# Square roots of two pairs of channel blocks together, a second buffer for the gated product, gate vectors turned by TensorE, another order of the steps

**Profile.** How to read it: one execution, slowest core, us unless ns; L and a number is a source line. 1 busy time by engine, 2 the same in 40 slices (tenths; PEclk the granted TensorE clock), 3 DMA queues, 4 the chain that set the end, 5 groups by cost and what they waited for, 6 DMA issues and landing times.

```text
span 1265.3 us, 16810 instructions; the slowest of 8 cores (1242.1 to 1265.3 us)
## 1 busy us (share of the span) xinstructions
PE 1107.8 (88%) x5256; PEld 506.0 (40%) x5256; DVE 594.5 (47%) x882; ACT 693.1 (55%) x1054; POOL 221.6 (18%) x319
## 2 busy tenths in 40 slices
PE   0367886588899998998989999999999999999993
PEld 0133432234354443443434444444444444444441
DVE  5583687645945747966676776401300220120022
ACT  0378895667658867483775844671164046116400
POOL 1521234143302213131220211000000000000000
PEclk9988998798899998887879999999999999999997
DMA  9999499997956999769942588740200200120120
GB/s 270 217 181 235 126 154 115 167 197 180 161 102 151 147 161 154 148 115 76 112 62 85 174 265 276 240 142 34 83 18 34 67 34 1 34 84 17 34 67 34
DMA packets 62071, 156.72 MB, mean 124 GB/s; under 512 B 7200, under 2 KB 22944, under 8 KB 59424
## 3 DMA queue, kind: packets, MB, share of 16 engines
q1 hardware_dynamic: 37184, 120.18, 33.1%
q0 software_dynamic: 24800, 35.46, 26.5%
HBM read 165.90 MB, written 50.34 MB: 171 GB/s over the span
## 4 chain that ended last, share of the span: by engine, by line
PE 69%; DMA 12%; DVE 5%; ACT 5%; issue 5%; SPq 2%; POOL 0%; DVEq 0%; ACTq 0%; POOLq 0%
PE ps L567 68%; DMA xt<-xin 5%; DMA q_mb<-mB 2%; DMA ada<-w_adaT 2%; DMA wTb<-w_adaT 2%; SPq L535 2%; DVE a L549 2%; DVE xr L549 1%; DMA h<-q_h 1%; PE ps L645 1%; ACT a L541 1%; ACT L541 1%; ACT xn L541 1%; ACT xr L541 1%; PE ps L1051 1%
## 5 line engine op out<-in xcount | busy, mean ns | idle before, releaser
L567 PE MATMUL ps<-h2T,wup 128*128 128x512 bf16 x1024 | 222.6, 379 | 0.3 <-ACT h2T L541 0.3
L567 PE MATMUL ps<-wdn,ff 128*128 128x512 bf16 x1024 | 221.7, 379 | 0.0
L549 DVE TENSOR_TENSOR ps<-ps,gtb 128x512 f32<-128x512 f32 x64 | 44.6, 698 | 366.7 <-PE ps L567 366.7
L549 DVE SCALAR_TENSOR_TENSOR xr<-ps,vecs,xr 128x511 f32<-128x511 f32 (+2 forms) x192 | 136.7, 743 | 39.8 <-ACT xr L541 35.0
L567 PEld LDWEIGHTS ps<-wdn,ff 128*128 128x128 bf16 x1024 | 100.2, 98 | 120.8
L567 PEld LDWEIGHTS ps<-h2T,wup 128*128 128x128 bf16 x1024 | 100.0, 98 | 120.3 <-issue 0.4
L541 ACT ACTIVATE junk<-x1r 128x1024 bf16<-128x1024 f32 x16 | 16.9, 1057 | 203.4 <-DVE x1r L549 203.4
L556 POOL TENSOR_SCALAR stat<-stat 128x1 f32<-128x1 f32 x65 | 15.9, 244 | 637.5 <-ACT junk L541 411.5
L556 POOL TENSOR_TENSOR thi<-thi,a 128x1024 f32<-128x1024 f32 x32 | 78.4, 2454 | 247.7 <-ACT a L541 183.1
L541 ACT ACTIVATE ps<-ps 128x512 f32<-128x512 f32 x128 | 74.8, 587 | 54.9 <-PE ps L567 54.8
L541 ACT ACT_TABLE_LOAD x70 | 89.8, 1283 | 24.6 <-PE ps L567 15.7
(11 more groups left out here) (117 smaller groups left out, 1486.1 us busy)
## 6 DMA issues: line engine op xcount, KB each, us to landing
wTb<-w_adaT SPq DMA_DIRECT2D x32, 512.0 KB, 13.8
xt<-xin SPq DMA_DIRECT2D x29, 512.0 KB, 10.3
ada<-w_adaT SPq DMA_DIRECT2D x16, 512.0 KB, 15.9
q_up<-w_up POOLq DMA_DIRECT2D x32, 256.0 KB, 13.1
q_dn<-w_dn POOLq DMA_DIRECT2D x32, 256.0 KB, 10.8
x1b<-xin SPq DMA_DIRECT2D x16, 512.0 KB, 5.6
q_x<-x1b SPq DMA_DIRECT2D x16, 512.0 KB, 9.0
wup<-q_up SPq DMA_DIRECT2D x8, 1024.0 KB, 14.1
```

What stands on the lines that cost most here:

```text
L549: return m(**args)
L567: ins = e.matmul(ps[tok.bank][:, lo:hi], lhsT=l, rhs=r, start=(first and i == 0), stop=(last and i == n - 1))
```

**Timings so far.**

| what | before |
|---|---|
| device time, median of 3 runs | 1274.81 us (1256.88 to 1277.2) |
| profiled execution, its own time | 1266.86 us |
| its span on the slowest core | 1265.3 us (cores 1242.1 to 1265.3) |
| TensorE busy | 1107.8 us, 88% |
| VectorE busy | 594.5 us, 47% |
| ScalarE busy | 693.1 us, 55% |
| GpSimd busy | 221.6 us, 18% |
| shares of the chain that ended last | TensorE 69%, DMA 12%, VectorE 5%, ScalarE 5%, issue 5% |

**Computes.**

```python
mod = silu(c) @ w_ada + b_ada
sh1, sc1, gt1, sh2, sc2, gt2 = split(mod, 6)
h = rmsnorm(x, norm_mix_g) * (1 + sc1) + sh1
x_rnn, y_rnn, u_pool, g_a, g_b = split(h @ w_in, 5)      # 5 x 1024 columns
xr = causal_conv4(x_rnn)
r = sigmoid(block_diag(xr, w_rg_a) + b_rg_a)             # 4 blocks of 256
i = sigmoid(block_diag(xr, w_rg_x) + b_rg_x)
a = exp(-8 * r * softplus(a_param))
hr = scan(h_t = a_t * h_(t-1) + sqrt(1 - a_t**2) * i_t * xr_t)
branch_a = (gelu(y_rnn) * hr) @ w_branch_a
branch_b = block_pool(u_pool) @ w_branch_b
x = x + gt1 * ((sigmoid(g_a) * branch_a + sigmoid(g_b) * branch_b) @ w_out)
h = rmsnorm(x, norm_mlp_g) * (1 + sc2) + sh2
x = x + gt2 * (relu(h @ w_up)**2 @ w_down)
out = rmsnorm(x, final_g)
# x (4, 4096, 1024) float32, w_up 1024 x 4096, w_down 4096 x 1024
```

**Change tried.** Each pass takes its pairs two by two: both go as far as the exponential, and then both take square, square root, product and scan; the first pair's square root is ordered behind the second pair's exponential. The gated product has two buffers in turn, the merge works in place in four buffers, and some buffers move. The gate vectors are split in three bfloat16 parts, turned to rows by a product with the identity, and stored as rows and no longer as single elements. Of the 32 late reads of the conditioning weight 28 and no longer 24 come early. The casts per point become a table, with fewer in passes 1 and 2. Some planned durations change, and the order comes from one stage weight and four random shifts of the ranks with fixed seeds.

```diff
+        rank_of = np.array([-height[i] + tilt * steps[i][5] for i in range(n)])
...
+        stages = sorted({s[5] for s in steps})
+        stage = np.array([stages.index(s[5]) for s in steps])
+        for seed in shakes:
+            whole, single = ((8.0, 0.0), (3.0, 0.0), (1.5, 0.5), (15.0, 0.0), (5.0, 0.0))[seed % 5]
+            r = np.random.RandomState(seed)
+            rank_of = rank_of + (whole * r.standard_normal(len(stages))[stage] + single * r.standard_normal(n))
+        got = self.place(pre, list(rank_of), hop, dma_gbps, keep, swap)
+        if got is None:
+            raise RuntimeError("the planner is stuck")
+        self.span, self.out, self.end, self.busy, _after, _extra, _b = got
...
+HOW = (5.0, 0, (2000001, 2000006, 2000029, 2000654))
...
+BATCH = True
 DVE_PROD = True
-NADA = 24
-DVE_MG = True
+NADA = 28
+MBLAG = 3.0
+HLAG = 12.0
+MLAG = 10.0
+CASTS = [None, (1, 1, 1, 1), (2, 1, 2, 1), (2, 2, 2, 2), (2, 2, 2, 2), (2, 2, 2, 2), (2, 2, 2, 2), (2, 2, 2, 2)]
...
-                    load(f"{nm}.{k}", out, in_, 0.8, rank, reads=[gate], sem=nm, eng="pool")
+                    load(f"{nm}.{k}", out, in_, 0.65, rank, reads=[gate], sem=nm, eng="pool")
...
+            for h in range(2):
+                for pr in (2 * h, 2 * h + 1):
...
+                        cast_some(CASTS[T][pr % 2], rc + 0.3, gk)
...
+                        act(thr[:, j, :], thr[:, j, :], AF.Exp, [rk[j], "dvm4"], [rk[j]], 0.82, rp, table=("exp",), scale=DV(DV_M4, c), bias=DV(DV_M4, c))
+                for pr in (2 * h, 2 * h + 1):
...
+                    mate = [f"thr{(n + 1) % 3}_{j}" for j in range(2)] if pr % 2 == 0 and BATCH else []
+                    act(a2[:, :, :], thr[:, :, :], AF.Square, rk, ak, 1.06, rp)
+                    act(a2[:, :, :], a2[:, :, :], AF.Sqrt, ak, ak, 1.06, rp, soft=mate, table=("sqrt",), scale=-0.25, bias=0.25)
...
+                        cast_some(CASTS[T][2 + pr % 2], rp + 0.3, gk)
...
+                        if DVE_PROD:
+                            dve("tt", [f"gel{2 * n2}", f"gel{2 * n2 + 1}"] + ak, [f"pA{main % 2}_{c0}", f"pA{main % 2}_{c0 + 1}"], 1.25, rp + 0.2, port=True, out=prodA[main % 2][:, c0:c0 + 2, :],
+                                in0=gel[:, gs, :], in1=a2[:, :, :], op=ALU.mult)
...
-                dve("stt", [w, "srow"], ["junk1", f"acc{16 + j}"], 1.33, r, port=True, out=junk1[:], in0=t[:], scalar=1.0, in1=srow[:],
+                dve("stt", [w, "srow"], [w, f"acc{16 + j}"], 1.33, r, port=True, out=t[:], in0=t[:], scalar=1.0, in1=srow[:],
...
-                N.add("sp", lambda e, gi=gi, gv=gv: e.dma_start(out=q_g[gi].rearrange("(c p) -> p c", p=P), in_=DV(gv), allow_slow_non_contiguous=True), reads=[gk], writes=[f"qg{gi}"], us=0.1, rank=6.9, sem=f"qg{gi}", mb=0.1)
+                pool("copy", [gk], ["gsp0"], 0.3, 6.9, out=gsp[:, 0, :], in_=DV(gv))
+                pool("tt", [gk, "gsp0"], ["dvt0"], 0.3, 6.9, out=DV(DV_T0), in0=DV(gv), in1=gsp[:, 0, :], op=ALU.subtract)
+                pool("copy", ["dvt0"], ["gsp1"], 0.3, 6.9, out=gsp[:, 1, :], in_=DV(DV_T0))
+                pool("tt", ["dvt0", "gsp1"], ["dvt1"], 0.3, 6.9, out=DV(DV_T1), in0=DV(DV_T0), in1=gsp[:, 1, :], op=ALU.subtract)
+                pool("copy", ["dvt1"], ["gsp2"], 0.3, 6.9, out=gsp[:, 2, :], in_=DV(DV_T1))
+                tok = Bank(True)
+
+                def turn(e, tok=tok):
+                    ins = None
+                    for i in range(3):
+                        ins = e.matmul(ps[tok.bank][0:8, 0:P], lhsT=gsp[:, i, :], rhs=ident[:], start=(i == 0), stop=(i == 2))
+                    return ins
+                N.add("pe", turn, reads=["gsp0", "gsp1", "gsp2", "ident"], writes=[tok], us=0.3, rank=6.9)
+                act(grow[:], lambda tok=tok: ps[tok.bank][0:8, 0:P], AF.Identity, [tok], ["grow"], 0.3, 6.9)
+                N.add("sp", dma_fn(q_g[gi].rearrange("(c p) -> c p", p=P), grow[:]), reads=["grow"], writes=[f"qg{gi}"], us=0.1, rank=6.9, sem=f"qg{gi}", mb=0.01)
...
-        tt_ = at("tt", [P, 2, TT], F32, E0 + 12 * K1)
-        tha = at("tha", [P, 2, TT], F32, E0 + 32 * K1)
-        merged = [at(f"mg{m}", [P, 8, TT], BF16, MG + m * 8 * K1) for m in range(4)]
+        THO = [E0 + 12 * K1, E0 + 14 * K1, E0 + 32 * K1, E0 + 34 * K1]
+        tha = [at(f"tha{i}", [P, TT], F32, THO[i]) for i in range(4)]
+        MGO = [MG, MG + 8 * K1, MG + 16 * K1, D2]
+        merged = [at(f"mg{m}", [P, 8, TT], BF16, MGO[m]) for m in range(4)]
+        prodA = [at(f"prodA{i}", [P, 8, TT], BF16, off) for i, off in enumerate((D3 + 8 * K1, MG + 24 * K1))]
...
-                group(tok2, [(w_aa[:, k, c * P:(c + 1) * P], prodA[:, k, :]) for k in range(8)], ["wa"] + [f"pA{k}" for k in range(8)], r, soft=[f"tt{i}"])
-                dve("stt", [f"tha{i}", tok2], [f"tt{i}"], 0.7, r, out=tt_[:, i, :], in0=tha[:, i, :], scalar=1.0, in1=bank(tok2), op0=ALU.add, op1=ALU.mult)
-                if DVE_MG:
-                    dve("tt", [f"tt{i}", "mBin"], [f"mg{m}_{c}"], 0.65, r, port=True, out=merged[m][:, c, :], in0=tt_[:, i, :], in1=mBin[:, c, :], op=ALU.add)
-                else:
-                    pool("tt", [f"tt{i}", "mBin"], [f"mg{m}_{c}"], 1.37, r, out=merged[m][:, c, :], in0=tt_[:, i, :], in1=mBin[:, c, :], op=ALU.add)
+                group(tok2, [(w_aa[:, k, c * P:(c + 1) * P], prodA[m % 2][:, k, :]) for k in range(8)], ["wa"] + [f"pA{m % 2}_{k}" for k in range(8)], r)
+                dve("stt", [f"tha{i}", tok2], [f"tha{i}"], 0.7, r, out=tha[i][:], in0=tha[i][:], scalar=1.0, in1=bank(tok2), op0=ALU.add, op1=ALU.mult)
+                dve("tt", [f"tha{i}", "mBin"], [f"mg{m}_{c}"], 0.65, r, port=True, out=merged[m][:, c, :], in0=tha[i][:], in1=mBin[:, c, :], op=ALU.add)
...
-            i = m % 2
-            load(f"h2_{i}", h2[i][:], q_h[m], 1.0, T - 1.0, reads=[f"qh{m}"])
-            load("mBin", mBin[:], q_mb[m], 1.0, T + 0.1, reads=[f"qmb{m}.{q}" for q in range(4)])
-            lru(T, lambda k, i=i: h2[i][:, k, :], [f"h2_{i}"], main=m)
+            for q in ((0, 1) if m == 0 else (m + 1,) if m < 3 else ()):
+                N.add("sp", dma_fn(h2[q % 2][:], q_h[q]), reads=[f"qh{q}"], writes=[f"h2_{q % 2}"], us=0.1, rank=4 + q - 1.0, sem=f"h2_{q % 2}", mb=1.0, lag=HLAG)
+            N.add("sp", dma_fn(mBin[:], q_mb[m]), reads=[f"qmb{m}.{q}" for q in range(4)], writes=["mBin"], us=0.1, rank=T + 0.1, sem="mBin", mb=1.0, lag=MLAG)
+            lru(T, lambda k, m=m: h2[m % 2][:, k, :], [f"h2_{m % 2}"], main=m)
...
-                ada_late(32 - NADA, (MG + 24 * K1, MG + 28 * K1), ("wTb3", "wTb4"), 4.2, 2.6 / max(32 - NADA, 1))
+                ada_late(32 - NADA, (C0 + 6400,), ("wTb3",), 4.2, 2.6 / max(32 - NADA, 1))
...
-        x1off = [D2, D2 + 4 * K1, U1, U1 + 4 * K1]
+        x1off = [E0, E0 + 4 * K1, U1, U1 + 4 * K1]
...
-                load(f"x1b{s}", x1b[s][:], xin[NTOK + row:NTOK + row + P, :], 0.5, r - 0.5)
+                N.add("sp", dma_fn(x1b[s][:], xin[NTOK + row:NTOK + row + P, :]), writes=[f"x1b{s}"], us=0.1, rank=r - 0.5, sem=f"x1b{s}", mb=0.5, lag=8.0)
...
-                group(tok, [(wup[q][:, k, j * P:(j + 1) * P], h2T[m][:, k, :]) for k in range(8)], [f"wup{q}.{j // 4}"] + [f"h2T{m}_{k}" for k in range(8)], r, soft=[f"ff{w}"])
+                group(tok, [(wup[q][:, k, j * P:(j + 1) * P], h2T[m][:, k, :]) for k in range(8)], [f"wup{q}.{j // 4}"] + [f"h2T{m}_{k}" for k in range(8)], r, soft=[f"ff{w}"] + (["wo"] if w >= 18 else []))
```

More of the change, by code:

```diff
@@ L326, in place @@
             if best is None:
-                raise RuntimeError("the planner is stuck")
+                return None
             t0, e, i = best
@@ L375, in place, with order @@
         return max(end), out, end, busy, after, extra, [k for s in steps for k in s[2] + s[3] if isinstance(k, Bank)]
-    def order(self, hop=0.15, dma_gbps=0.28, keep=1, tilts=(2.0, 5.0, 10.0), swap=8.0, rounds=4):
+    def order(self, tilt=10.0, rounds=1, shakes=(), hop=0.15, dma_gbps=0.28, keep=1, swap=8.0):
         steps = self.steps
@@ L389, in order @@
             height[i] = own + max([height[j] + (0.02 if steps[j][0] == s[0] else hop) for j in post[i]], default=0.0)
[L390 to L415, removed]
@@ L416, in order @@
-        self.span, self.out, self.end, self.busy, banks = best
-        for k, b in banks:
-            k.bank = b
+        rank_of = np.array([-height[i] + tilt * steps[i][5] for i in range(n)])
+        for _ in range(rounds):
+            got = self.place(pre, list(rank_of), hop, dma_gbps, keep, swap)
+            if got is None:
+                raise RuntimeError("the planner is stuck")
+            span, out, end, busy, after, extra, _b = got
+            started = dict(out)
+            late = [span] * n
+            nxt = [[] for _ in range(n)]
+            for a, b in extra:
+                nxt[a].append(b)
+            for i, t in reversed(out):
+                lim = span
+                s = steps[i]
+                whole = end[i] - t
+                if after[i] >= 0:
```

(119 more changed lines are left out.)

9 lines of the change are left out of this document (2 added, 7 removed).

**Estimate beforehand.** TensorE was taken to set the end, with room only before 704 us: about 25 us idle, 8 us idle and 10 us of clock, 43 us off 1274.8, gave 1232 us, range 1204 to 1260.

**Effect.** The edit saved 3.8% of the run time.

The kernel after took 1215.11 us (median of 4 runs) and the kernel before 1266.2 us (median of 4 runs on the same chip); the ratio is 0.962, 95% interval 0.950 to 0.974. This ratio and all later ones leave out executions in which the cores of one die ran at a lower granted clock and took longer, while the medians are over all executions, which moves none of them by more than about 2 us.

What follows compares the result with a forecast made beforehand.

Steps and rivals of the forecast that it cites:

- Transfers close the chain, and fewer casts ease the queues.: Passes 1 and 2: twelve casts leave, four half-megabyte reads come, so queues should ease; 26.93 us for the mixer-B product cited.
- About 30 table loads go, 38 us of ScalarE.: ScalarE: square roots in pairs should drop about 30 of 70 table loads of 1283 ns, 38 us.
- 8 of the 16 idle us between 448 and 704 us, and 10 us of clock.: TensorE: second product buffer helps 448 to 704 us, about 8 of 16 us idle; clock adds 10 us.
- About 25 of the 64 idle us between 64 and 448 us.: TensorE ahead of 448 us: about 25 of the 64 us it stands idle would be gained.
- The way to the other side: New order delays first square roots and starves VectorE's scans; 16 holds would eat the 43 us, leaving 1275 us.

**Why the prediction was right in its sum and wrong in its terms.**

The forecast was 1232 us, 43 us less than the 1274.8 us from which it started, with a range of 1204 to 1260; the kernel took 1215 us, 51 us less than the kernel before beside it. The direction was right, and so was the place, TensorE's idle time in the recurrence ahead of 704 us. The terms behind the sum were not, and that they added up this near is in part luck: the store that weighed as much as the casts is not among them.

**The main cause.** Most of the gain is relief of the DMA engines and of the transfers that wait behind them. The kernel before stores each of two gate vectors in single elements, 4 KB each. The first store, issued at 185 us on core 7, landed after 41 us; the casts to bfloat16 took 68% of the DMA engines' time in the same 42 us for 2.24 MB, and the engines were full at 110 GB/s. An input tile took 38.7 us to land, and TensorE was idle for 33.5 of the 64 us from 192 us on. With the stores turned into rows, the early casts cut from 32 to 20, and every other step in its old order, the kernel went from 1281 to 1237 us, 44 of the 62 us by which the whole change (1219 us) beat the kernel before on that chip. The other 18 us came with the new steps and buffers only in the new order: the new steps ordered by the old procedure took 0.965 of the time before, no better than the old steps in the old order with the two reliefs (0.964), against 0.951 for the whole change. In the profiled executions the two parts lie in different stages. By 448 us the slowest core after had done 1798 matmuls; core 7 with the two reliefs alone had done 1819, and 1711 in the kernel before. Between 448 and 704 us the reliefs alone brought nothing (1045 against 1056 matmuls), and only the whole change did (1117). These shares hold for one way through the change, from the kernel before. Taken back out of the kernel after, one at a time, the fewer casts were worth 13 us, the stores as rows 5.5 us, the pairs of square roots about 21 us and the new order about 18 us, so that no list of fixed shares describes it.

**"Transfers close the chain, and fewer casts ease the queues."** Right, but the sum had no price of its own for it. Cutting the casts alone brought the old kernel to 0.973 of its time, and an input tile then landed after 19.5 us and not 38.7. Putting them back into the new one cost 13 us.

**The store of the gate vectors was left out.** The forecast took no term for it and does not mention it. Turning the vectors alone, with the old order, brought the old kernel to 0.971 of its time, 37 us, and an input tile then landed after 14.9 us. Its cost was not its bytes: 1243 packets under 512 B went through the engines in the 42 us from 185 us on. The Trainium skill states on its page "DMA: Bandwidth & Descriptors", in its section "Specifications", that transfers below 512 B do a read-modify-write. The trace agrees that such a store is slow, and shows more, that the transfers beside it wait too; it does not show which mechanism does it. The second store cost in another way: on core 3 of the kernel before it landed after 28 us, the load that reads it stood at the head of SyncE's queue until then, and TensorE waited 11.2 us for the input of the next pass behind it. With the vectors turned no core waits there. No run separates the two stores. The price depends on the moment: put back into the new kernel, where the first comes at about 450 us and not at 185 us, and where TensorE waits on no core for the input behind the second, they cost 5.5 us, which is hardly clear of noise, and not 37.

**"About 30 table loads go, 38 us of ScalarE."** Nearly twice too large: 70 became 54, 16 loads of 1283 ns, 20.5 us. On core 7 they went from 37 to 25 between 448 and 704 us, but only from 29 to 27 between 64 and 448 us, where the forecast looked for most of its gain; it had not counted them by stage. The page "ScalarE: Activation LUTs" of the Trainium skill gives about 1283 ns for a load in its section "What ACT_TABLE_LOAD costs", and the trace agrees. With the loads put back in the new order the kernel took 0.967 of the time before and not 0.951, about 21 us more, so the pairing matters there. But the new steps under the old procedure had 50 loads, fewer still, and took 0.965: fewer loads alone did not bring the time down. Whether it is the loads themselves or the moved steps that cost 21 us was not separated.

**"8 of the 16 idle us between 448 and 704 us, and 10 us of clock."** The idle time that was read, 15.6 us, is that of core 1; on core 7 it fell from 20.3 to 15.7 us, 4.6 us and not 8. The clock of 0.86 was misread as room: it belongs to core 1, one of two cores that ran a long stretch at 0.81; core 7 had 0.96 in the same stage and then 0.97. What clock the change gave back on core 7 it gave earlier, where TensorE stopped standing idle: from 0.89 to 0.95 between 64 and 448 us. What the 0.81 costs in the time, which is that of the slowest core, is not settled. In the executions of the kernel before that the experiments' ratios keep, 28 of 88 cores had a mean clock under 0.945 and took 1279 us in the median, the others 1256 us; of 224 cores in the other kernels none had so low a mean clock. But that line is drawn through clocks that lie close together, the slowest of the others was at 1260 to 1276 us in each execution, and core 3 of the profiled one took 1264.0 us at 0.950, against 1265.3 us for core 1. By this line such cores account for only a part of the 62 us, under 8 us in five of the six executions on that chip. The rest of the cores gained too: from 1256 us in the median to 1212 us on that chip. Why the store and the casts decide whether a core falls into this clock is open. Before it, core 1 had been busy for 6 of the 12 us from 488 us on, with the clock down to 0.54; but core 2 was busy for 2 of the 8 us from 494 us on, also came down to 0.54, and returned to 1.00.

**"About 25 of the 64 idle us between 64 and 448 us."** Near: 21 us on core 7 (70.6 to 49.5 us), and 14.7 us if core 7 after is set against core 1, from which the forecast was read.

**The way to the other side**, an order that fits the planner's durations but not the chip's and starves VectorE's scans, for 1275 us, did not come. The scans do wait longer, 21.9 us and not 7.9, but TensorE, which sets the end, does not lose by it: its idle time fell. The new order was worth about 18 us on the chip (0.965 against 0.951). How the seeds of its random shifts were chosen is not on record. What share the second product buffer and the four more early reads of the conditioning weight have was not tried alone.

**What to carry to other kernels.**

Look for stores of single elements by their time to land and by the count of packets under 512 B, not by their bytes, and ask what else was in flight and what stands behind them in their queue: two stores of 4 KB cost 37 us while input tiles took 38.7 us to land instead of 14.9. Where the DMA engines are the limit, take work off them before cutting instructions elsewhere; then try the order again, since the same new steps took 0.965 of the time before in one order and 0.951 in another. Read the clock and the idle time of several cores before taking those of the slowest as room.

**What was not expected of the hardware.**

A granted clock of 0.81 held for some 150 us, from 506 to 656 us but for two short drops, on cores 0 and 1 of the profiled execution before, while cores 2 and 3 of the same die were at 1.00 between 506 and 566 us. The page "TensorE: Matmul & The Clock Gate" of the Trainium skill, in its Part 1, knows a third state of 13/16 (81.2%), and says that it takes the whole die; here two cores of four had it. Casts on the software queue took 68% of the DMA engines' time for 2.24 MB in 42 us, beside 35.9% for 2.35 MB of ordinary transfers and the store; with fewer of them in flight, nearly as many bytes (2.21 MB) took 29.5% of 64 us. In the profiled execution after, one core of each neighbouring pair (0, 3, 5 and 7) took 1210.8 to 1213.4 us and the other 1193.7 to 1195.3 us; why is open.
